# Loading the experts' down weights from ScalarE's queue in a two-layer decoder step

## The chip, the cores and the metric

The kernel runs on one core of one Trainium2 chip. The metric is the device time of one execution in microseconds (us). TensorE is called PE, VectorE DVE, ScalarE ACT, GpSimd POOL and SyncE SP.

## The reference, cut to what matters

The reference is one inference step of a decoder trunk with two layers over 528 prompt tokens and 64 sample tokens, 592 in all. Each layer has a mixer (attention and two recurrent heads), a layer norm, and a mixture of 16 experts of which each token uses two. The change touches only the mixture:

```python
def moe(x, router_w, router_bias, w_gate, w_up, w_down):
    ...                       # w: the two chosen experts' gates of each token
    hg = jnp.einsum('nd,edf->nef', xt, w_gate)    # d 1024, f 256, 16 experts
    hu = jnp.einsum('nd,edf->nef', xt, w_up)
    hh = jax.nn.silu(hg) * hu * w[:, :, None].astype(x.dtype)
    return jnp.einsum('nef,efd->nd', hh, w_down).reshape(B, T, D)
```

All weights are float32. The gate, up and down weights of one expert are 1 MiB each, so the experts of a layer bring 48 MiB.

## The kernel before, in words

The kernel computes an expert only for the tokens that chose it. Token rows are written to a table in device memory (`x_rows`). Each expert e gathers up to 128 of them with an indirect DMA into `xg` (three buffers, 0.5 MiB), issued by POOL. An expert with more than 128 tokens gets an overflow tile behind the 16 regular ones. The products of an expert go through `yt` (two buffers) to a second table, `y_rows` (0.5 MiB), from which the tokens gather their two rows at the end of the layer.

PE works through the experts in a written-out order (lines 975 to 984). Iteration e is: `turn_h(e - 1)`, `up(e)`, `turn(e + 1)`, `down(e - 1)`:

- `turn_h(e - 1)` transposes the hidden rows of the expert before (2 transposes, L439); it waits for DVE's `h_done`.
- `up(e)` multiplies the gathered rows by the gate and up weights (8 matmuls of 512 columns in float32, which the profile shows as 16, L955). It waits for `wgu`, the buffer of gate and up weights, of which there are two.
- `turn(e + 1)` transposes the next expert's rows (8 transposes, L439).
- `down(e - 1)` multiplies by the down weights (4 matmuls, 8 in the profile, L971). It waits for `wdn`, also two buffers.

ACT does, in iteration e, `gate_exp(e)` (an exponential, L1324), `x_in(e + 1)` (two copies of the transposed rows, L1036) and `y_out(e - 1)`: it waits for the write of `yt` two experts ago, copies the two product banks `("dn", l, e, 0)` and `("dn", l, e, 1)` as they fill (L1036), and issues the write of `y_rows` from its own DMA queue (L1334). DVE computes the gated product from the exponential (L1911 to L1917) and copies the transposed hidden rows (L1381).

SP loads the weights, in a fixed order of instructions, each of which it finishes before the next (`ld` is a DMA issued by SP, L2086):

```python
def load_expert(e):
    if e >= 2:
        sp.wait_ge(filled, index[("up", l, e - 2)] + 1)
    ...                       # gate and up weights of e into wgu[e % 2]
    if e >= 2:
        sp.wait_ge(filled, index[("dn", l, e - 2, 1)] + 1)
    ...                       # down weights of e into wdn[e % 2]
```

`filled` counts the PSUM banks that PE has finished, so a wait on a bank is met when the group of that bank and all before it are done. Experts 0 and 1 are loaded ahead of the loop; from expert 2 on the loads follow one another on SP. The bank `("dn", l, e - 2, 1)` is the last thing of PE's iteration e - 1, while `("up", l, e - 1)`, for which the load of the following expert's gate and up weights waits, is done in the middle of that iteration.

The loads are issued on the hardware queue q1 (SP), the writes of `y_rows` on q10 (ACT), the gathers on q0 (POOL).

Of the kernel before, what the change touches and what calls it, by code (L numbers as in the profile page):

```python
# [21 lines left out]
P = 128  # L22
# [26 lines left out]
E = 16  # L49
# [91 lines left out]
def build(nc, I, O, at, ncols):  # L141
    with ExitStack() as ctx:
# [5 lines left out]
        def S(name):  # L148

            if name not in sems:  # L150
                sems[name] = ctx.enter_context(nc.semaphore(name))
            return sems[name]
# [158 lines left out]
        wdn = moe.get(2, 2, D)  # L311
# [54 lines left out]
        index = {}  # L366
# [6 lines left out]
        filled = S("bank_filled")  # L373

        def full(eng, key):

            eng.wait_ge(filled, index[key] + 1)

        def bank(key):
            return ps[:, index[key] % 8, :]  # L380

        def rel(ins, key, who):

            assert plan[index[key]] == who, key
            ins.then_inc(rel_sem[who], 1)
# [635 lines left out]
        def _(act):  # L1021
# [11 lines left out]
            def copy(key, dst, src, scale=None):  # L1033
                full(act, key)
                if scale is None:
                    rel(f_(dst, src, ACT.Copy), key, "A")  # L1036
                else:
                    rel(f_(dst, src, ACT.Copy, scale=scale), key, "A")
# [43 lines left out]
            for l in range(DEPTH):  # L1082
# [243 lines left out]
                def y_out(e):  # L1326
                    n = l * E + e
                    if n >= 2:
                        act.wait_ge(S(f"y_written{e % 2}"), 16 * (n // 2))
                    for x in range(2):  # L1330
                        copy(("dn", l, e, x), yt[:, e % 2, x * 512:(x + 1) * 512], bank(("dn", l, e, x)))
                    act.drain().then_inc(S("y_copied"), 1)
                    act.wait_ge(S("y_copied"), n + 1)
                    act.dma_start(y_rows[e * P:(e + 1) * P, :], yt[:, e % 2, :]).then_inc(S(f"y_written{e % 2}"), 16)  # L1334

                x_in(0)
                for e in range(E + 1):
                    if e < E:
                        gate_exp(e)
                    if e + 1 < E:  # L1340
                        x_in(e + 1)
                    if e >= 1:
                        y_out(e - 1)
# [740 lines left out]
        def _(sp):  # L2084
            def ld(dst, src, name):
                return sp.dma_start(dst, src, allow_slow_non_contiguous=True).then_inc(S(name), 16)  # L2086
# [56 lines left out]
            for l in range(DEPTH):  # L2143
# [28 lines left out]
                for k in range(2):  # L2172
                    for d0, s0, n, st in ((0, 0, NOPE, 64), (512, NOPE, ROPE, 32), (768, NOPE + 16, 16, 32), (784, NOPE, 16, 32)):
                        d = wuq[:, k, d0 - d0 % 32:(d0 - d0 % 32) + H * st].rearrange("p (h c) -> p h c", h=H)
# [15 lines left out]
                def load_expert(e):  # L2190
                    if e >= 2:
                        sp.wait_ge(filled, index[("up", l, e - 2)] + 1)
                    for x, nm in enumerate(("moe_w_gate", "moe_w_up")):
                        ld(wgu[:, e % 2, :, x * F:(x + 1) * F], I[nm][l, e].rearrange("(k p) f -> p k f", p=P), f"wgu{e % 2}")
                    if e >= 2:
                        sp.wait_ge(filled, index[("dn", l, e - 2, 1)] + 1)
                    ld(wdn[:, e % 2, :, :], I["moe_w_down"][l, e].rearrange("(k p) d -> p k d", p=P), f"wdn{e % 2}")

                load_expert(0)
                load_expert(1)  # L2200
                for j in range(NSLOT, KD):
                    load_slot(l * per + len(CHUNKS) + j)
# [7 lines left out]
                for e in range(2, E):  # L2210
                    load_expert(e)
# [80 lines left out]
```

## Time and profile before

| | |
|---|---|
| time, median of 3 runs | 1788.73 us (1782.74 to 1789.83) |
| the profiled execution, its own time | 1786.22 us |
| its span in the profile, first to last instruction | 1784.4 us |
| PE busy | 1481.1 us, 83% |
| DVE, ACT, POOL busy | 699.8, 427.2, 125.8 us |
| mean granted clock of TensorE | 0.876 |
| DMA, bytes in all | 220.66 MB, mean 124 GB/s |

The span is 1.8 us shorter than the time of the same execution. Busy times are averages over stages with different limits: the two expert loops run from about 648 us to 851 us and from about 1503 us to 1707 us of the span. Layer 1 has one overflow tile, layer 0 none.

### The profile page before, as it was taken

What the parts mean: (1) busy time and instruction counts of PE and PEld (TensorE: products, weight loads), DVE (VectorE), ACT (ScalarE), POOL (GpSimd) and SP (SyncE); (2) the same over time, 40 slices, a digit from 0 to 9 for tenths busy, and PEclk for the clock granted to TensorE, in tenths of its full rate; (3) what the DMA queues carried; (4) which work ended last, traced back from release to release, by engine and by line L of the source; (5) the groups of instructions that cost most, each with busy time, mean ns of one, the idle gap of its engine ahead of it and who ended that gap; (6) DMA issues with size and microseconds to landing.
All of it is one profiled execution on the core that took longest, in us unless ns stands there. A gap on an engine that the chain in (4) does not pass through costs nothing.

```text
span 1784.4 us, 19819 instructions
## 1 busy us (share of the span) xinstructions
PE 1481.1 (83%) x7809; PEld 980.4 (55%) x7809; DVE 699.8 (39%) x1351; ACT 427.2 (24%) x933; POOL 125.8 (7%) x157
## 2 busy tenths in 40 slices
PE   2999997799989769999099999779988976999960
PEld 2767665566667634444077676556666754444420
DVE  3542552675311332222444246356641124222217
ACT  2221112444310402212133111144431031122210
POOL 1000000200100010000210000111010001000002
PEclk9989985889989679999599898578998976999985
DMA  8211012110350049997532010212034203899935
GB/s 266 70 48 36 25 31 49 68 60 1 119 175 15 0 161 311 338 337 261 169 65 60 24 36 25 43 25 116 1 119 146 67 0 124 277 344 347 299 117 170
DMA packets 190989, 220.66 MB, mean 124 GB/s; under 512 B 47992, under 2 KB 164168, under 8 KB 188712
## 3 DMA queue, kind: packets, MB, share of 16 engines
q1 hardware_dynamic: 173800, 152.16, 28.2%
q0 software_dynamic: 12336, 49.82, 7.8%
q10 hardware_dynamic: 4752, 17.30, 2.4%
q8 instruction: 67, 1.10, 0.3%
q14 instruction: 34, 0.28, 0.0%
HBM read 187.39 MB, written 31.83 MB: 123 GB/s over the span
## 4 chain that ended last, share of the span: by engine, by line
PE 69%; DMA 12%; DVE 9%; issue 3%; ACT 3%; SPq 2%; DVEq 2%; ACTq 0%; POOLq 0%; POOL 0%; PEldq 0%
PE ps L482 14%; DMA over<-in_moe_w_up 9%; PE ps L439 8%; PE ps L955 8%; PE ps L900 7%; PE ps L971 3%; PE ps L760 3%; PE ps L683 2%; SPq L2086 2%; PE ps L804 2%; PE ps L912 2%; PE ps L860 2%; PE ps L615 2%; PE ps L827 1%; DMA y_rows<-over 1%
## 5 line engine op out<-in xcount | busy, mean ns | idle before, releaser
L1036 ACT ACTIVATE over<-ps 128x512 f32<-128x512 f32 (+10 forms) x378 | 179.9, 502 | 495.2 <-PE ps L482 159.2
L482 PE MATMUL ps<-xT,wslot 128*128 128x296 f32 x960 | 257.4, 427 | 0.0
L955 PE MATMUL ps<-over 128*128 128x512 f32 x512 | 234.1, 611 | 21.9 <-DMA over<-in_moe_w_up 20.2
L482 PEld LDWEIGHTS ps<-xT,wslot 128*128 128x128 f32 x960 | 187.0, 198 | 59.1 <-issue 7.4
L439 PE MATMUL ps<-const,over 128*128 128x128 f32 (+3 forms) x1036 | 163.2, 295 | 56.6 <-DMA over<-x_rows,fetch 11.5
L439 PEld LDWEIGHTS ps<-const,over 128*128 128x128 f32 (+3 forms) x1036 | 123.6, 144 | 107.7 <-issue 48.4
L955 PEld LDWEIGHTS ps<-over 128*128 128x128 f32 x512 | 97.1, 195 | 139.1 <-issue 113.5
L1381 DVE COPY over<-ps 128x512 f32<-128x512 f32 (+6 forms) x172 | 87.8, 524 | 125.6 <-PE ps L482 67.4
L900 PE MATMUL ps<-mix,wslot 128*128 128x296 f32 x512 | 131.4, 420 | 1.5 <-PEq L392 1.5
L1911 DVE TENSOR_SCALAR over<-over 128x256 f32<-128x256 f32 x33 | 9.7, 294 | 284.6 <-ACT over L1324 259.1
L900 PEld LDWEIGHTS ps<-mix,wslot 128*128 128x128 f32 x512 | 99.2, 194 | 33.1 <-issue 1.9
L971 PE MATMUL ps<-over 128*128 128x512 f32 x256 | 115.3, 593 | 1.2 <-DVE over L1381 1.2
L439 PE MATMUL ps<-const,zT 128*128 128x128 f32 x192 | 31.2, 316 | 53.4 <-ACTq L1069 48.3
L2052 POOL DMA_INDIRECT over<-x_rows,fetch x32 | 30.4, 951 | 617.6 <-DVEq L1377 339.7
L971 PEld LDWEIGHTS ps<-over 128*128 128x128 f32 x256 | 46.3, 190 | 48.5 <-issue 48.5
L1324 ACT ACTIVATE over<-ps 128x256 f32<-128x256 f32 x32 | 12.3, 385 | 248.0 <-PE ps L955 248.0
L1800 DVE SCALAR_TENSOR_TENSOR zT<-xT,ps 128x296 f32<-128x296 f32 x32 | 14.8, 463 | 118.1 <-PE ps L900 118.1
L1913 DVE RECIPROCAL over<-over 128x256 f32<-128x256 f32 x33 | 57.9, 1753 | 2.8 <-issue 0.4
L760 PE MATMUL ps<-over 96*128 96x512 f32 (+3 forms) x128 | 57.2, 561 | 0.0
L439 PEld LDWEIGHTS ps<-const,zT 128*128 128x128 f32 x192 | 25.9, 167 | 56.7 <-issue 43.4
L683 PE MATMUL ps<-over 128*128 128x296 f32 x128 | 38.4, 465 | 20.1 <-DVEq L392 20.1
L912 PE MATMUL ps<-routerw,xT 128*128 128x16 f32 (+1 forms) x160 | 31.9, 358 | 22.2 <-ACTq L1051 22.2
(367 smaller groups left out, 1888.2 us busy)
## 6 DMA issues: line engine op xcount, KB each, us to landing
over<-in_moe_w_gate SPq DMA_DIRECT2D x33, 1024.0 KB, 9.7
over<-in_moe_w_up SPq DMA_DIRECT2D x33, 1024.0 KB, 12.2
over<-in_moe_w_down SPq DMA_DIRECT2D x33, 1024.0 KB, 5.9
y_rows<-over ACTq DMA_DIRECT2D x33, 512.0 KB, 7.2
wslot<-in_w_in SPq DMA_DIRECT2D x30, 512.0 KB, 3.9
wslot<-in_w_out SPq DMA_DIRECT2D x16, 512.0 KB, 3.9
y_rows<-over SPq DMA_DIRECT2D x1, 4608.0 KB, 13.5
x_rows<-zT SPq DMA_DIRECT2D x2, 2048.0 KB, 7.0
```

The lines of the kernel that those rows point to most:

```text
L439: return nc.tensor.transpose(out, in_, ident[0:n, 0:n])
L482: i = mm(b[:, 0:HALF], wslot[:, u % NSLOT, k, :], xT[:, k, SH[h]], start=(k == 0), stop=(k == KD - 1))
L615: i = mm(o[:, s * TS:(s + 1) * TS], cns[:, j, s, x * DH:(x + 1) * DH], mqw[:, j, hd % 2, TP + s * TS:TP + (s + 1) * TS], start=False, stop ...
L683: i = mm(b[:, 0:HALF], wuq[:, k, m * P:(m + 1) * P], cq[:, k, SH[h]], start=(k == 0), stop=(k == 1))
L760: mm(b[:, 0:z], qh[0:96, hd, q0:W], kh[0:96, hd, 0:z], start=True, stop=False)
L900: i = mm(b[:, 0:HALF], wslot[:, u % NSLOT, k, :], mix[:, k, SH[h]], start=(k == 0), stop=(k == KD - 1))
L912: i = mm(b[0:r, t * E:(t + 1) * E], xT[:, k, t * P:t * P + r], routerw[:, k, :], start=(k == 0), stop=(k == KD - 1))
L955: i = mm(b, xgT[:, e % 2, k, :], wgu[:, e % 2, k, :], start=(k == 0), stop=(k == KD - 1))
L971: i = mm(b, hT[:, e % 2, f, :], wdn[:, e % 2, f, x * 512:(x + 1) * 512], start=(f == 0), stop=(f == 1))
L1036: rel(f_(dst, src, ACT.Copy), key, "A")
L1381: rel(v.tensor_copy(dst, src), key, "D")
L1913: v.reciprocal(e_h, e_h)
```

## The change

From expert 2 on, the load of the down weights leaves SP's `load_expert` together with its wait. ACT issues it instead, in `y_out(e)`, for expert e + 2, behind its two copies of expert e's products and ahead of its drain and the write of `y_rows`. There is no wait of its own: the second copy has waited for the bank `("dn", l, e, 1)`, with which the reading of `wdn[e % 2]` is done. The semaphore of the load and its count stay as they are. SP keeps the gate and up weights of all experts, the down weights of experts 0 and 1, and the weights of an overflow tile.

```diff
@@ y_out, ACT
                     for x in range(2):
                         copy(("dn", l, e, x), yt[:, e % 2, x * 512:(x + 1) * 512], bank(("dn", l, e, x)))
+                    if e + 2 < E:
+                        act.dma_start(wdn[:, e % 2, :, :], I["moe_w_down"][l, e + 2].rearrange("(k p) d -> p k d", p=P)).then_inc(S(f"wdn{e % 2}"), 16)
                     act.drain().then_inc(S("y_copied"), 1)
                     act.wait_ge(S("y_copied"), n + 1)
                     act.dma_start(y_rows[e * P:(e + 1) * P, :], yt[:, e % 2, :]).then_inc(S(f"y_written{e % 2}"), 16)
@@ load_expert, SP
                         sp.wait_ge(filled, index[("up", l, e - 2)] + 1)
                     for x, nm in enumerate(("moe_w_gate", "moe_w_up")):
                         ld(wgu[:, e % 2, :, x * F:(x + 1) * F], I[nm][l, e].rearrange("(k p) f -> p k f", p=P), f"wgu{e % 2}")
-                    if e >= 2:
-                        sp.wait_ge(filled, index[("dn", l, e - 2, 1)] + 1)
-                    ld(wdn[:, e % 2, :, :], I["moe_w_down"][l, e].rearrange("(k p) d -> p k d", p=P), f"wdn{e % 2}")
+                    if e < 2:
+                        ld(wdn[:, e % 2, :, :], I["moe_w_down"][l, e].rearrange("(k p) d -> p k d", p=P), f"wdn{e % 2}")
```

## Rows read from the trace of the kernel before

**Rows 1.** The page: span, PE's busy time, and the group of the up products.
```profile
span 1784.4 us, 19819 instructions
...
PE 1481.1 (83%) x7809; PEld 980.4 (55%) x7809; DVE 699.8 (39%) x1351; ACT 427.2 (24%) x933; POOL 125.8 (7%) x157
...
L955 PE MATMUL ps<-over 128*128 128x512 f32 x512 | 234.1, 611 | 21.9 <-DMA over<-in_moe_w_up 20.2
```

**Rows 2.** Waits, 640 to 860 us (layer 0): total us, times, longest.
```profile
PE ps L955 <- DMA over<-in_moe_w_up: 9.4, 11, 1.7
```

**Rows 3.** Waits, 1500 to 1760 us (layer 1).
```profile
PE ps L955 <- DMA over<-in_moe_w_up: 10.9, 8, 1.9
```

**Rows 4.** The chain that ended last, layer 0: start us, us, what.
```profile
673.29 0.23 PE ps L439 x2
...
674.25 12.31 DMA over<-in_moe_w_up
...
686.61 7.13 PE ps L955 x16
...
694.61 3.44 PE ps L971 x8
698.05 0.23 PE ps L439 x2
...
834.27 7.15 PE ps L955 x16
```

**Rows 5.** The chain that ended last, layer 1.
```profile
1529.42 0.23 PE ps L439 x2
...
1679.46 7.13 PE ps L955 x16
...
1691.12 6.88 PE ps L955 x16
```

**Rows 6.** Timeline, layer 0, the turn of two iterations: start us, us, instruction.
```profile
698.08 0.37 SPq L2086 DMA_DIRECT2D over<-in_moe_w_down  x1
698.09 0.60 ACT L1036 ACTIVATE over<-ps 128x512 f32<-128x512 f32 x1 [1.06 <-PE ps L971]
698.22 7.13 PE L955 MATMUL ps<-over 128*128 128x512 f32 x16
...
698.79 0.33 ACTq L1334 DMA_DIRECT2D y_rows<-over  x1
...
699.19 1.27 SPq L2086 DMA_DIRECT2D over<-in_moe_w_up  x1
...
705.39 0.39 ACT L1324 ACTIVATE over<-ps 128x256 f32<-128x256 f32 x1 [6.71 <-PE ps L955]
```

**Rows 7.** Windows: busy time of each engine, PE's clock, DMA share, GB/s.
```profile
692.00:694.00 2.00, 2.00 (x9) 0.99 (x8) 0.00 (x0) 0.22 (x1) 0.00 (x0) 1.00 1.07 385
...
698.50:700.50 2.00, 2.00 (x6) 0.80 (x6) 0.23 (x1) 0.18 (x1) 0.00 (x0) 1.00 0.62 94
...
674.00:834.00 160.00, 150.80 (x441) 72.12 (x439) 42.75 (x64) 34.24 (x65) 9.39 (x10) 1.00 1.00 331
1530.00:1690.00 160.00, 149.12 (x439) 71.83 (x438) 42.69 (x65) 34.10 (x65) 10.29 (x11) 1.00 1.01 335
700.50:723.50 23.00, 21.58 (x66) 10.39 (x65) 6.64 (x10) 5.33 (x10) 1.88 (x2) 1.00 1.05 359
```

**Rows 8.** The page, DMA issues: count, KB each, median us to landing.
```profile
over<-in_moe_w_up SPq DMA_DIRECT2D x33, 1024.0 KB, 12.2
over<-in_moe_w_down SPq DMA_DIRECT2D x33, 1024.0 KB, 5.9
y_rows<-over ACTq DMA_DIRECT2D x33, 512.0 KB, 7.2
```

**Rows 9.** Up weights' tile, 640 to 860 us (14 loads).
```profile
DMA to landing us min/median/max: 10.1/12.2/12.9
```

**Rows 10.** Down weights' tile, whole span (33 loads).
```profile
DMA to landing us min/median/max: 5.7/5.9/13.9
```

## The prediction

> **What bounds the kernel now.** I read the page first. PE is busy 83% of the span, and the group of the up products is the one large PE group with idle time ahead of it that a DMA ends: 21.9 us, 20.2 of it the up weights [rows 1]. The waits of each layer's stretch give the same: 9.4 us in layer 0, 10.9 us in layer 1 [rows 2, 3], 20.3 us together. That is all that the change can touch; outside the expert loops SP and ACT do what they did.
>
> The chain of waits tells why these waits come at every second expert. In layer 0, PE ends an iteration at 673.29 us with the transposes of the hidden rows, SP then issues three loads, and the up weights land 12.31 us after their issue at 674.25; PE starts the up products at 686.61 [rows 4]. An iteration that waits for nothing lasts 11.61 us: from 686.61 to the next up products at 698.22 [rows 4, 6]. In layer 1 it is 1691.12 - 1679.46 = 11.66 us [rows 5]. What the loop really takes is (834.27 - 673.52) / 13 = 12.37 us per expert in layer 0 and (1691.12 - 1529.65) / 13 = 12.42 us in layer 1 [rows 4, 5] (the 13 iterations from the start of up(2), which is the end of the 0.23 us row, to the start of up(15)). So the loop runs 0.76 us per expert above what PE needs.
>
> The mechanism is the order on SP's queue. The up weights of expert e + 1 go into the buffer that up(e - 1) releases. That happens 7.13 us into iteration e - 1, but on SP they stand behind the down weights of e, which wait for down(e - 2), the end of that iteration. The issue of the up load comes 699.19 - 698.22 = 0.97 us after the next iteration has begun [rows 6], and 12.2 us later it lands [rows 8]. Two iterations must therefore last 11.61 + 0.97 + 12.2 = 24.8 us, or 12.4 us each, which is what the chain shows. Had PE not to wait, it would be 23.2.
>
> **The change part by part.**
>
> *SP loses the wait and one DMA per expert* (14 per layer). The gate and up loads of e + 1 are now issued when up(e - 1) is done. From PE's end at 673.52 to the up issue at 674.25 SP takes 0.73 us with a down and a gate issue between [rows 4]; I keep 0.7 for the gate issue alone, so the up load is issued at about 7.13 + 0.7 = 7.85 us in iteration e - 1, where it was 11.61 + 0.97 = 12.58. It is 4.7 us earlier, and the down weights' 1 MiB no longer goes ahead of it. PE needs it at 2 x 11.61 = 23.2 us. So the load may take 23.2 - 7.85 = 15.4 us.
>
> Does it? The shortest landing of the 14 is 10.1 us and the longest, with the down load ahead and the write of y and the gather between, 12.9 us [rows 9]. From below: 10.1, nothing in the way. From above: 10.1 us plus everything else that an expert moves in front of it: down 1.05 MB, y 0.52 MB and gather 0.52 MB, 2.1 MB at 359 GB/s [rows 7] = 5.8 us, so 15.9 us. The upper end supposes that all of it is served first, though ACT issues the down load and the write only some 4.5 us later, when by these rates a good part of the gate weights should be in. I take about 13, near the 12.9 that was measured with all neighbours present; the wait of PE is then gone with 2 us to spare. At the upper end an expert would take (7.85 + 15.9) / 2 = 11.88 us, and the gain would be (12.40 - 11.88) x 26 = 13.5 us.
>
> *Do the DMA engines have room?* One expert moves 3 MiB of weights, 0.5 of gathered rows and 0.5 of products, 4.19 MB. In 11.61 us that is 361 GB/s. The loop now averages 331 and 335 GB/s [rows 7]. But it has holes: behind each landing before the next burst the rate falls to 94 GB/s for 2 us, every second expert, while PE waits or is about to [rows 7]. Between two holes 23 us in a row run at 359 GB/s, and a stretch of gate weights alone at 385 [rows 7]. With 359 an expert takes 11.68 us, 0.07 above PE: 26 x 0.07 = 1.8 us lost at most, and the ramp has slack (the up load of expert 3 is no longer held to 674.25, and the last three experts fetch no rows). The DMA share is no help to decide this: it reads 1.00 over the stretch at 331 GB/s and 1.05 at 359 [rows 7], so it goes past one and doesn't show what is left.
>
> A sentence on the notes: the Trainium skill, "DMA: Bandwidth & Descriptors", section "Rules for kernel authors", says that spreading DMAs over the queues of SP, ACT and GpSimd gives no bandwidth, because all run on the same 16 engines. It speaks against the change if the engines bind; the rows show that here they have holes of 2 us, and the gain I count is an earlier issue and no bandwidth. By that rule alone the gain would be nil, which is the second rival below.
>
> *ACT gains one DMA per expert.* By ACT's write of y an issue costs 0.33 us, by SP's of the down load 0.37 [rows 6]: 28 x 0.37 = 10.4 us of ACT's queue. It lies behind the second copy, which ends at 698.69, and pushes the write from 698.79 to 699.2. What stands behind it on ACT is the drain, the write and then gate_exp, which waits for PE until 705.39 in the same iteration [rows 6]: 6.3 us of cover, so nothing is on the path. If the issue stalled for longer than that, gate_exp, the gated product and PE's next turn_h would be late one for one.
>
> *The down load itself* is issued at 698.7 instead of 698.08 [rows 6], 0.6 us later. It is needed by down(e) one whole iteration and 8 us later, some 19 us on; its landing was 5.9 us in the median and 13.9 at most [rows 8, 10]. Beside gate and up weights it may take 8 to 12. *The write of y* now follows 1 MiB in its own queue: 7.2 us [rows 8] plus up to 5.9 = 13.1. ACT waits for it only before the copy two experts on, 20 us later. Both cost nothing, and both have over 5 us of cover.
>
> *The ends of the loops.* The last two experts' `y_out` issues no load, so the tail, the overflow tile and the final gathers only move forward. DVE and POOL are driven by PE.
>
> **Sum.** Layer 0: 834.27 - (673.52 + 13 x 11.61) = 9.8 us. Layer 1: 1691.12 - (1529.65 + 13 x 11.66) = 9.9 us. Together 19.7 us, in line with the 20.3 us of waits. I leave 1 us for waits that remain here and there: 18.7 us off 1786.2 us, the profiled execution's own time (its span 1784.4 and 1.8 around it), makes 1767.5 us. The median of the runs shown lies 2.5 us above that execution and their spread is 7 us; against the median I name 1769 us.
>
> **The rivals.** Faster and slower mean more than 0.5% (8.9 us) from 1788.7, about what a measurement of this kernel can tell from no change.
>
> *Forecast: PE binds.* Gain 16 to 21 us, 1766 to 1773 us. Chance 0.66.
>
> *The landing or the rate binds partly.* The up load lands after 15.9 us, or the rate stays at 350 GB/s when three queues mix small and large packets (11.98 us per expert, gain 26 x 0.42 = 11 us). Gain 9 to 16 us: 1773 to 1780 us. For it: the share is 1.00 and the room is thin, 361 wanted and 359 seen. Against it: 385 for gate weights alone, and that the 23 us at 359 include the slow start of each burst. Chance 0.16.
>
> *Nothing is won: the engines are full.* If 331 to 335 GB/s is what they give, the holes only move: 4.19 MB at 335 is 12.5 us per expert, the 12.4 of now. Time 1780 to 1790 us. For it: the share. Against it: 23 us at 359. Chance 0.12.
>
> *Slower: ACT's queue stalls.* ACT issues the load and the write back to back, and then must serve gate_exp. If issuing blocks because the queue is full, each us beyond the 6.3 of cover is paid at each of 28 loads: a stall of 7.3 us would cost 28 us, less the 19.7 won, so the kernel loses from a stall of 7.0 us on, and by over 8.9 us, to 1798 us, from 7.3 on. SP's up issue shows 1.27 us instead of 0.6 at times [rows 6], so some blocking exists, far from 7. Chance 0.06 (with any other way of slowing).
>
> **How the numbers follow.** Faster 0.66 + 0.16 = 0.82; same 0.12; slower 0.06. The range takes the forecast and the partial case with their base's spread, and touches the third: 1763 to 1781 us.
>
> **What would show it.** Right: the waits of the up products for the up weights fall from 20.3 us to under 2; successive up products lie 11.6 us apart in every iteration; SP's gate issue comes 0.2 us behind the up products, and the up load lands in 12 to 14 us; the window over 13 iterations reads 350 GB/s or more with no 2 us hole at 94. Wrong: landings of 15 us and more with PE still waiting; a loop that stays at 335 GB/s; PE waiting for the down weights or for the gated product with ACT's exponential late; or a wait of ACT for the write of y.

## The result and the profile after

The changed kernel takes 1759.5 us (median of 4 runs, 1758.31 to 1761.37), the kernel before 1787.16 us in the same comparison (4 runs, 1782.74 to 1789.83). The ratio is 0.9849 with a 95% interval of 0.9825 to 0.9873: faster, by 27.7 us between the medians. The prediction said 1769 us, 1763 to 1781. Direction and mechanism were as forecast, the forecast gain was too small, and the time lies 3.5 us below the range. All ratios here compare fast executions alone and are not quotients of the medians; the one slow execution is the 1817.89 us of the late order with the down weights from ACT.

The page of the changed kernel: span, PE's busy time, the group of the up products, and the issues of DMAs.

```profile
span 1759.6 us, 19819 instructions
...
PE 1476.6 (84%) x7809; PEld 979.9 (56%) x7809; DVE 699.4 (40%) x1351; ACT 426.7 (24%) x933; POOL 124.2 (7%) x157
...
L955 PE MATMUL ps<-over 128*128 128x512 f32 x512 | 232.3, 608 | 3.2 <-DMA over<-in_moe_w_up 1.6
...
over<-in_moe_w_up SPq DMA_DIRECT2D x33, 1024.0 KB, 14.7
over<-in_moe_w_down ACTq DMA_DIRECT2D x28, 1024.0 KB, 8.6
y_rows<-over ACTq DMA_DIRECT2D x33, 512.0 KB, 9.2
```

The idle time of the up products that the up weights end falls from 20.2 us [rows 1] to 1.6 us. The landing of the up weights has not become shorter but longer, 14.7 us where it was 12.2 [rows 8]; it is hidden. The down weights and the write of the products land later too, and nobody waits for them.

The chain that ended last, layer 0, from the start of up(2) on:

```profile
672.85 6.87 PE ps L955 x16
679.72 0.87 PE ps L439 x8
680.59 3.44 PE ps L971 x8
684.03 0.22 PE ps L439 x2
684.25 6.88 PE ps L955 x16
691.13 0.02 issue
691.15 0.37 SPq L2088
691.51 0.04 issue
691.56 15.68 DMA over<-in_moe_w_up
707.24 0.04 issue
707.28 7.13 PE ps L955 x16
...
822.38 6.88 PE ps L955 x16
```

An iteration is now 684.25 - 672.85 = 11.40 us, and the up products in it 6.87. SP issues the gate load 0.02 us behind the end of the up products and the up load at 691.56, 7.31 us into the iteration. Only behind the longest landings (15.68 us here, 16.0 at most in this layer) does PE still wait: those up products start late, and in the chain they take 7.13 us, not 6.87. 13 iterations last 822.38 - 672.85 = 149.53 us in layer 0.

Windows over the same 13 iterations of both layers: the length, the busy time of PE, its weight loader, DVE, ACT and POOL, the granted clock, the DMA share and GB/s.

```profile
672.85:822.38 149.53, 148.68 (x444) 72.32 (x443) 43.16 (x65) 34.62 (x66) 9.33 (x10) 1.00 0.99 351
1515.36:1665.13 149.77, 148.96 (x443) 72.38 (x443) 43.15 (x65) 34.62 (x66) 10.26 (x11) 1.00 1.00 354
```

PE is busy for all but 0.85 and 0.81 us. The rate rose from 331 and 335 GB/s [rows 7] to 351 and 354, while the DMA share was 1.00 and 1.01 before and 0.99 and 1.00 after: the share said nothing about room.

### The profile page after: what moved, and what is told of

Same layout as the page of the kernel before. It is cut to its first block, busy times and chain, and to the rows that moved or that the text cites. A ratio compares the mean times of both kernels' runs of the same rounds, so it can differ in the third digit from the quotient of the medians.

```text
span 1759.6 us, 19819 instructions
## 1 busy us (share of the span) xinstructions
PE 1476.6 (84%) x7809; PEld 979.9 (56%) x7809; DVE 699.4 (40%) x1351; ACT 426.7 (24%) x933; POOL 124.2 (7%) x157
## 3 DMA queue, kind: packets, MB, share of 16 engines
q1 hardware_dynamic: 166184, 122.80, 23.1%
## 4 chain that ended last, share of the span: by engine, by line
PE 74%; DVE 9%; DMA 7%; issue 3%; ACT 3%; DVEq 2%; SPq 1%; ACTq 0%; PEldq 0%; POOL 0%; POOLq 0%
PE ps L482 14%; PE ps L955 11%; PE ps L439 9%; PE ps L900 7%; DMA over<-in_moe_w_up 4%; PE ps L971 4%; PE ps L760 3%; PE ps L683 2%; PE ps L804 2%; PE ps L912 2%; PE ps L860 2%; PE ps L615 2%; PE ps L827 1%; SPq L2088 1%; DMA y_rows<-over 1%
## 6 DMA issues: line engine op xcount, KB each, us to landing
over<-in_moe_w_up SPq DMA_DIRECT2D x33, 1024.0 KB, 14.7
over<-in_moe_w_down SPq DMA_DIRECT2D x5, 1024.0 KB, 12.2
```

## The experiments

The loops are compared by the time from the start of up(2) to the start of up(15), as the timeline has them. "Outside" is the rest of the span, in which all these kernels do the same work (but for the one without loads, whose first and last loads of a loop are missing there too). The kernel with one MiB more per expert is not in the table.

| kernel | layer 0 | layer 1 | outside | span |
|---|---|---|---|---|
| before | 160.9 | 161.5 | 1462.0 | 1784.4 |
| before, second profile | 164.0 | 161.7 | 1458.3 | 1784.0 |
| changed | 149.5 | 149.8 | 1460.3 | 1759.6 |
| changed, second profile | 148.4 | 150.6 | 1452.2 | 1751.3 |
| early order, SP alone | 148.2 | 148.2 | 1456.2 | 1752.5 |
| late order, down weights from ACT | 174.9 | 163.0 | 1458.0 | 1795.9 |
| no loads | 148.2 | 148.2 | 1457.8 | 1754.1 |
| three gate/up buffers | 148.2 | 148.2 | 1457.9 | 1754.2 |
| write first | 150.4 | 150.0 | 1459.7 | 1760.1 |
| held to the end of the transposes | 152.6 | 155.1 | 1451.9 | 1759.5 |
| held to the half of the down products | 157.9 | 159.0 | 1468.0 | 1784.8 |

**The changed kernel once more.** No edit.

> The changed kernel once more, so that the others have it beside them. Its gain was 27.7 us between medians but 24.8 us between the two profiled spans, and the two expert loops explain 22.9 of it. If the other 2 to 5 us are scatter of the parts that the change does not touch, the gain here may come out anywhere from 22 to 28 us; if something outside the loops really became shorter, the time outside the two loops is again about 2 us below the kernel before.

Measured: 1756.09 us (6 runs, 1752.01 to 1767.26) against 1786.54 (11 runs), ratio 0.9851, interval 0.9815 to 0.9887. The outside was 1452.2 us, 8 us less than in the first profile of the same kernel. What lies outside the loops thus scatters by more than the 2 us in question. Part of this comes ahead of anything that the change touches: the first up products of layer 0 start at 647.0 and 642.5 us in the two profiles of the changed kernel.

**The kernel before once more.** No edit.

> The kernel before once more, for a second profile. So far the time outside the two stretches of 13 iterations is 1462.0 us in the one profile of before and 1452.2 to 1460.3 us in five profiles of kernels with the early order. If that is scatter, this profile lies anywhere between 1452 and 1462; if the early order also shortens something outside, it lies at 1461 to 1463 again. The stretches themselves should be 160.9 and 161.5 us again, within 1 us.

Measured: one time, 1785.84 us. The outside was 1458.3 us, inside the range of the other profiles, so nothing here says that the order shortens anything outside; the first up products of layer 0 start at 641.4 us, where they started at 647.9. Layer 1 repeated within 0.2 us, but layer 0 took 164.0 us, 3 us more than expected. Its chain shows where, at the one landing of 13.51 us:

```profile
741.66 13.51 DMA over<-in_moe_w_up
755.17 0.04 issue
755.21 8.83 PE ps L955 x16
764.04 0.88 PE ps L439 x8
...
769.39 12.06 DMA over<-in_moe_w_up
781.45 0.04 issue
781.50 7.13 PE ps L955 x16
```

The up products take 8.83 us there instead of 7.13. The windows across them (the column ahead of the last two is the granted clock) show the clock at 0.50 of its full speed, the level of 1.2 GHz, for over 2 us:

```profile
753.00:755.20 2.20, 0.00 (x0) 0.00 (x0) 0.00 (x0) 0.00 (x0) 0.00 (x0) 1.00 1.07 406
...
757.00:758.00 1.00, 1.00 (x3) 0.48 (x2) 0.00 (x0) 0.00 (x0) 0.00 (x0) 0.50 0.98 390
758.00:759.00 1.00, 1.00 (x3) 0.48 (x2) 0.00 (x0) 0.00 (x0) 0.00 (x0) 0.50 1.01 392
...
760.00:761.00 1.00, 1.00 (x4) 0.51 (x3) 0.00 (x0) 0.00 (x0) 0.00 (x0) 1.00 1.09 384
```

PE had waited 2.95 us ahead of them, the longest such wait of that profile; behind the others, of up to 1.71 us, the products took 7.13. The lower clock is thus 1.7 of the 3 us; the other 1.4 are in the loader's waits, 13.9 us in this layer against 12.5.

**Early order on SP alone.** Of the 2 by 2 of order and queue, the changed kernel is early and ACT, the kernel before late and SP. This is early and SP: the down weights go back to SP, behind the gate and up weights of the next expert. The edit is shown against the changed kernel.

```diff
-                    if e + 2 < E:      # in y_out
-                        act.dma_start(wdn[:, e % 2, :, :], ...)
+                def load_down(e):
+                    sp.wait_ge(filled, index[("dn", l, e - 2, 1)] + 1)
+                    ld(wdn[:, e % 2, :, :], I["moe_w_down"][l, e].rearrange("(k p) d -> p k d", p=P), f"wdn{e % 2}")
...
                     if e < 2:
                         ld(wdn[:, e % 2, :, :], ...)
+                    if e >= 3:
+                        load_down(e - 1)
...
+                load_down(E - 1)
```

> All loads stay on SP, but the gate and up weights of e are issued ahead of the down weights of e - 1. Theory (the order did it, not the queue): the up load is issued some 7.8 us into the iteration as in the changed kernel, the loops run at 11.4 to 11.5 us per expert, and the time is that of the changed kernel within 3 us. Rival (two hardware queues are served faster than one): the rate stays near 335 GB/s, 12.4 us per expert, and most of the gain of 23 us in the loops is missing.

Measured: 1755.74 us (5 runs, 1752.62 to 1758.66), ratio 0.9833, interval 0.9802 to 0.9865: the changed kernel's gain, without ACT's queue. The rival is out. In the loops it does even better. Windows over the 13 iterations of each layer:

```profile
669.46:817.61 148.15, 148.15 (x444) 72.24 (x443) 43.17 (x65) 34.62 (x66) 9.37 (x10) 1.00 1.00 355
1511.73:1659.89 148.16, 148.16 (x444) 72.28 (x443) 43.16 (x65) 34.61 (x66) 10.30 (x11) 1.00 1.02 359
```

PE is busy throughout. The up weights' landings in layer 0 (14 loads), first of this kernel, then of the changed one:

```profile
DMA to landing us min/median/max: 8.8/12.7/14.1
```

```profile
DMA to landing us min/median/max: 8.4/14.7/16.0
```

On one queue the down weights wait their turn behind the up weights, and take 11.4 us in the median to land, which is harmless. On two queues they are served beside them, and the up weights, the ones that PE needs first, come 2 us later.

**Late order, down weights from ACT.** The fourth corner.

```diff
                     if e >= 2:
                         sp.wait_ge(filled, index[("up", l, e - 2)] + 1)
+                    if e >= 3:
+                        sp.wait_ge(filled, index[("dn", l, e - 3, 1)] + 1)
```

> The changed kernel (down weights from ACT's queue), but SP's gate and up load of expert e waits for the end of down(e - 3) as well, as it in effect did before. Theory (the order did it): the gain is gone. Two iterations last 11.40 us and 0.6 us for the issues and the landing L of the up weights: with L at 12.2 us, as before, 12.1 us per expert and about 1773 us; with L at 14.7 us, since the down weights and the write now share the engines with it from the start, 13.35 us and about 1805 us. Rival (the second queue did it): 11.5 us per expert and 1757 us.

Measured: 1795.97 us (10 runs, 1783.46 to 1817.89), ratio to before 1.0032, interval 0.9995 to 1.0069: no gain, if anything a loss. With the queue alone changed, the gain is gone. The ten times spread over 34 us: four lie at 1783 to 1786 us, like the kernel before, and six at 1794 us and above; the profile is of one of these, 1797.71 us. The landing was 13.3 us in layer 0 (10.4 to 14.1), between my two cases, which makes 12.65 us per expert; layer 1 took 12.54. Layer 0 took 13.45, for a reason that I had not reckoned with. Its chain:

```profile
722.46 13.28 DMA over<-in_moe_w_up
735.74 0.04 issue
735.78 8.83 PE ps L955 x16
744.61 0.87 PE ps L439 x8
745.48 3.44 PE ps L971 x8
...
749.41 13.48 DMA over<-in_moe_w_up
762.89 0.04 issue
762.93 8.83 PE ps L955 x16
```

Five times in that layer the up products took 8.83 us, each time behind a wait of 2.20 to 3.04 us; behind all waits of the two layers that were 1.85 us or shorter they took 7.13. That closes the account of the layer: 18.1 us of waits of PE's weight loader for the up weights and five times 1.7 us make 26.6, and the layer took 174.9 - 148.2 = 26.7 us more than an early order without waits. The granted clock across the ones at 735.78:

```profile
735.80:738.00 2.20, 2.20 (x3) 0.95 (x4) 0.00 (x0) 0.00 (x0) 0.00 (x0) 0.61 1.08 365
738.00:740.00 2.00, 2.00 (x4) 0.87 (x3) 0.00 (x0) 0.00 (x0) 0.00 (x0) 0.58 1.05 339
740.00:742.00 2.00, 2.00 (x6) 0.89 (x5) 0.00 (x0) 0.00 (x0) 0.00 (x0) 1.00 0.98 355
```

**No loads**, from the changed kernel; PE's waits for the weights are met by the first two experts' loads, and the kernel leaves out the loads of the other 14.

```diff
-                    if e + 2 < E:      # in y_out
-                        act.dma_start(wdn[:, e % 2, :, :], ...)
...
-                for e in range(2, E):
-                    load_expert(e)
```

> No expert weights are loaded from expert 2 on (all experts use the weights of experts 0 and 1), so nothing of the loops waits for weights. Theory (TensorE alone takes 11.40 us per expert when it never waits, not the 11.61 of the prediction): 13 iterations last 148.2 us in each layer, 2.9 us less than the changed kernel in both together, so it is faster than the changed kernel by 3 us and no more. Rival (11.61 is the floor, and the changed kernel's extra gain is elsewhere): 150.9 us.

Measured: 1755.29 us (6 runs, 1747.10 to 1760.60), ratio 0.9824, interval 0.9791 to 0.9857. The loops take 148.15 and 148.16 us, the theory's 148.2. Window of layer 0:

```profile
669.11:817.26 148.15, 148.15 (x444) 72.24 (x443) 43.16 (x65) 34.62 (x66) 9.37 (x10) 1.00 0.23 83
```

PE's floor is 11.40 us per expert, and the early order on SP reaches it with all the traffic (355 and 359 GB/s) on. Even with the loads gone there is nothing more to win in the loops than the changed kernel's last 3 us.

**Three gate/up buffers**, from the changed kernel; loads, matmuls and semaphores go by `e % 3`.

```diff
-        wgu = moe.get(2, KD, 2 * F)
+        wgu = moe.get(3, KD, 2 * F)
...
-                    if e >= 2:
-                        sp.wait_ge(filled, index[("up", l, e - 2)] + 1)
+                    if e >= 3:
+                        sp.wait_ge(filled, index[("up", l, e - 3)] + 1)
```

> The changed kernel with a third buffer for gate and up weights, so that these are requested one iteration earlier. Theory (the few waits left are landings of 15.5 to 16.1 us against 15 that are allowed): no wait for up weights is left, 148.2 us per 13 iterations, 3 us less than the changed kernel. Rival (the rate binds: 368 GB/s are wanted at 11.40 us and some 362 were seen): the waits stay, and the time is the same within 1 us.

Measured: 1757.92 us (5 runs, 1754.98 to 1760.36), ratio 0.9846, interval 0.9815 to 0.9878. The loops are at 148.2 us in both layers, as the theory said; 3 us are too few to show in the times. The waits left in the changed kernel are landings that are too long for two buffers, not a lack of rate.

**Write first**: the changed kernel with ACT's two DMAs exchanged.

```diff
-                    if e + 2 < E:
-                        act.dma_start(wdn[:, e % 2, :, :], ...)
                     act.drain().then_inc(S("y_copied"), 1)
                     act.wait_ge(S("y_copied"), n + 1)
                     act.dma_start(y_rows[e * P:(e + 1) * P, :], ...)
+                    if e + 2 < E:
+                        act.dma_start(wdn[:, e % 2, :, :], ...)
```

> The changed kernel with the write of the products issued ahead of the down weights on ACT. Both have over 5 us of cover, so the time is that of the changed kernel within 2 us; the write lands some 3 us sooner and the down weights some 1 us later. Rival (what goes first on ACT's queue decides when the up weights land): their landing moves by more than 1 us from 14.7 us and the few waits in the loops change.

Measured: 1760.3 us (6 runs, 1751.35 to 1763.43), ratio 0.9829, interval 0.9794 to 0.9865. The write lands in 6.5 us instead of 9.2, the down weights in 9.6 instead of 8.6, the up weights in 15.0 instead of 14.7. The order of these two does not matter.

**One MiB more per expert**, from the changed kernel; `spare` is two buffers of 1 MiB that nobody reads.

```diff
                         act.dma_start(wdn[:, e % 2, :, :], ...)
+                        if n >= 2:
+                            act.wait_ge(S(f"spare{e % 2}"), 16 * ((l * (E - 2) + e) // 2))
+                        act.dma_start(spare[:, e % 2, :, :], I["moe_w_down"][l, e + 2].rearrange("(k p) d -> p k d", p=P)).then_inc(S(f"spare{e % 2}"), 16)
```

> The changed kernel with one more MiB per expert (the down weights once more, into a spare buffer that nobody reads, from ACT's queue). It measures what the engines can give: 5.24 MB per expert. At the 362 GB/s seen outside holes that is 14.5 us per expert and about 1835 us; at 385 GB/s, which the gate weights alone ran at, 13.6 us and 1812 us. If the engines had room beyond that, it would stay nearer to 1760 us.

Measured: one time, 1815.47 us, 54 us above the changed kernel's profiled run, and near the 1812 us expected at 385 GB/s. A window of layer 0 in which PE waits 5.18 us for the up weights, and a longer one:

```profile
682.00:697.00 15.00, 9.82 (x32) 4.71 (x30) 3.32 (x5) 2.67 (x5) 0.94 (x1) 1.00 1.05 393
```

```profile
700.00:820.00 120.00, 108.68 (x306) 51.73 (x305) 29.89 (x45) 23.98 (x45) 7.51 (x8) 0.96 1.05 382
```

The engines give 382 GB/s over 120 us and 393 over 15, with the share at 1.05 as at 359 GB/s; in layer 1 it is 372 over the 130 us from 1550. One expert in 11.61 or 11.40 us needs 361 or 368 GB/s, so there is some room left, though thin by the 372, and the up weights' landing, not the rate, was the limit before. PE waited between 2.82 and 8.19 us for the up weights eight times in the two loops, and the products behind took 8.63 to 8.83 us each time, again 1.5 to 1.7 us over 7.13; a part of the 54 us is that.

**Held a little longer.** Two kernels that delay only SP's gate and up loads of the changed kernel.

```diff
+                    if e >= 3:      # the first of the two
+                        sp.wait_ge(filled, index[("xg", l, e - 1, 1)] + 1)
...
+                    if e >= 3:      # the second
+                        sp.wait_ge(filled, index[("dn", l, e - 3, 0)] + 1)
```

> The changed kernel with SP's gate and up load held 0.87 us longer, to the end of the 8 transposes behind the up products. Theory (two iterations must hold the issue time and the landing): the up load is issued 8.7 us into the iteration; with the landing of 14.7 us that makes (8.7 + 14.7) / 2 = 11.7 us per expert, against 11.50 in the changed kernel: 5 us slower in all. Rival (the landing shortens as much as the issue is delayed, since the engines work off the same bytes): 11.5 us per expert, no change.

> The same, held to the first half of the down products, 2.6 us later than in the changed kernel. Theory with a landing of 14.7 us: (10.4 + 14.7) / 2 = 12.55 us per expert, 27 us slower than the changed kernel and no better than before. Rival (the landing shortens to about 12.5 to 13): 11.5 to 11.7 us per expert, at most 5 us slower. It tells whether the earliness is needed in full or whether the last microseconds alone cost.

Measured: one time each, 1761.32 and 1786.69 us. These single times hold an outside that differs by 16 us, so only the loops can be read: 307.6 us in both layers for the first and 316.9 for the second, 8 and 18 us above the changed kernel's 299.3. Per expert that is 11.83 and 12.19 us. The up loads were issued some 8.4 and 10.2 us into the iteration, not 8.7 and 10.4, and landed in 14.4 and 14.1 us in the median, so (8.4 + 14.4) / 2 = 11.4 and (10.2 + 14.1) / 2 = 12.15. The second fits; the first is 0.4 too low. Its landings run from 9.6 to 16.5 us, and 2 x 11.4 - 8.4 = 14.4 are allowed, so a median does not tell its time: the late ones cost, and the early ones give nothing back, since PE has its floor. The rival, that the landing shortens as much as the issue is delayed, is wrong for both, and so is my own case of 27 us for the second.

## Why the prediction was right and wrong

*What bounds the kernel, and the mechanism: right.* The four corners show it. Early order gives 148 to 151 us per 13 iterations on either queue; late order 161 to 164 on SP and 163 to 175 on ACT. The queue by itself gives nothing. The Trainium skill ("DMA: Bandwidth & Descriptors", "Rules for kernel authors") says that spreading over the issuing engines' queues brings no bandwidth; the runs agree (355 and 359 GB/s on one queue, 351 and 354 on two), and still the second rival drawn from it, no gain, failed, since the gain was an order of issue.

*PE's floor: the step that failed.* The prediction took 11.61 and 11.66 us as "an iteration that waits for nothing" [rows 4 to 6]. Neither waited for nothing: each begins with up products that had just waited (1.70 and 1.92 us), and by the chain these take 7.13 us, against 6.87 of products that follow on. The timeline of the changed kernel shows what the chain's two figures hold:

```profile
695.48 7.03 PE L955 MATMUL ps<-over 128*128 128x512 f32 x16
707.28 7.13 PE L955 MATMUL ps<-over 128*128 128x512 f32 x16 [0.24 <-DMA over<-in_moe_w_up]
...
718.78 7.03 PE L955 MATMUL ps<-over 128*128 128x512 f32 x16
```

These two iterations last 11.80 and 11.50 us, 0.50 more than two of 11.40, for a wait of the matmuls of 0.24 us. Products that follow on take 7.03 us and start 0.16 us before the end of the transposes ahead, from which the chain counts them; a late load loses that overlap and 0.10 us more. The wait of PE's weight loader, 0.48 us there, has nearly the whole of it. The loader's waits in the kernel before, layer 0, then layer 1:

```profile
PEld ps L955 <- DMA over<-in_moe_w_up: 12.5, 13, 1.9
```

```profile
PEld ps L955 <- DMA over<-in_moe_w_up: 13.0, 9, 2.2
```

25.5 us, 5.2 more than the 9.4 + 10.9 of the matmuls [rows 2, 3] on which the sum was checked. The true floor could be had from the rows that were shown: up products of 6.88 us at 1691.12 [rows 5], 0.25 us less than those at 1679.46, which brings the 11.66 us down to 11.41. The loops without loads and those of the early order on SP measure it, 148.15 / 13 = 11.40 us. With 11.40 the sum is (160.75 - 148.2) + (161.47 - 148.2) = 25.8 us in place of 19.7. The waits that remained were 1.3 + 1.6 = 2.9 us, where 1 was left for them. That makes 22.9, which is what the loops gained between the two profiles by the chain's starts (23.1 by the table's), and not 18.7: the term was 4.2 us too small.

*The rest, and luck.* The floor alone does not put the time outside the range: 1769 less 4.2 is 1764.8 us. The other 5.3 us are not of the mechanism: 1.9 by which the profiled executions differ beyond the loops (24.8 against 22.9), 1.5 that I had added for the median, and 1.9 by which the changed kernel's median lies below its profiled execution. The outside scatters between 1452 and 1468 us in eleven profiles, which is enough for the 2 us between 22.9 and 24.8 and the 5 us between 22.9 and 27.7. A second part may be that the late order sometimes falls to the lower clock, as the second profile of before did, for 1.7 us; how often it does in timed runs, no trace shows. How much of the 27.7 us is either stays open.

*The landing: a little worse than forecast.* A landing of 15 us and more with PE still waiting was one of the signs of being wrong, and it came, at a price of 2.9 us. 13 us were expected, 14.7 came, and 16.0 for the longest of layer 0, where 15.9 was my upper end "with all served first". The allowance came out as reckoned, 22.8 - 7.3 = 15.5 us against 15.4: the iterations are shorter, and the up load's issue comes 0.5 us sooner in them than the 7.85 us. It was a near thing, and the early order on SP alone has 1.4 us to spare.

*The rate: right that it does not bind, wrong on the room.* The 1.8 us of loss at 359 GB/s was not needed; 372 to 382 GB/s are to be had over a loop. The hole at 94 GB/s was also misread: PE was busy through those 2.00 us [rows 7] and did not wait. The Trainium skill ("DMA: Bandwidth & Descriptors", "Specifications") lists about 358 GB/s per core as the HBM limit, a stack's rate halved between two cores; this kernel runs on one core, and the measurement decides, 372 to 393 GB/s.

*ACT's queue: right.* Its 28 issues cost nothing. The profile shows the down load's issue (0.39 us) beside the second copy, not behind it; the write starts 0.70 us behind the copy's start, as before, so it was not delayed at all. *Down weights and write: right*, 8.6 and 9.2 us against cover of 19 and 20. *The slower rival* did not come up.

*The chances* put 0.82 on faster, rightly. The forecast's own bounds, 16 to 21 us, were drawn from the waits of one view and one floor; 23 us in the loops and a scatter of several us were outside.

## What to carry to other kernels

A queue that waits in order holds back every load behind the wait: before adding a queue or a buffer, put the loads in the order in which their buffers come free. Where two transfers compete, try one queue in order of need: here it landed the urgent one sooner than two queues side by side (12.7 against 14.7 us). Take TensorE's floor from a stretch in which neither it nor its weight loader waits at all, and add the waits of the loader, not of the matmuls.

## What was not expected of the hardware

A wait of TensorE costs more than the idle time that its matmuls show. A wait for the up weights of 0.24 us cost 0.50 us, and by the chain the 16 matmul instructions behind it take 7.13 us instead of 6.87; the weight loader's waits have this in them. What they do not have is the clock. Behind waits of 2.20 to 3.04 us (six in two profiles) the products take 8.83 us, since the granted clock falls to 0.50, the level of 1.2 GHz, inside them and returns to 1.00; behind every wait of up to 1.92 us in the profiles of before and of the late order on ACT they took 7.13. A load that comes a little later can thus cost 1.7 us more than its lateness. Longer waits cost no more than that on top: behind 3.14 to 5.18 us in layer 0 of the kernel with one MiB more, too, they took 8.83.

The DMA share in the windows reads 1.00 at 331 GB/s and at 354, 1.02 at 359 on one queue, and 1.05 at 359 in the kernel before and at 382. It doesn't measure room; bytes per time against a run with more bytes do.
